# A two-layer decoder trunk: the gates' low-rank projection moved into q and k's matmuls, and u's projection later in the iteration

**Profiler page.** How to read it: one execution, slowest core, us unless ns; L and a number is a source line. 1 busy time by engine, 2 the same in 40 slices (tenths; PEclk the granted TensorE clock), 3 DMA queues, 4 the chain that set the end, 5 groups by cost and what they waited for, 6 DMA issues and landing times.

```text
span 1639.0 us, 29196 instructions; the slowest of 8 cores (1624.5 to 1639.0 us)
## 1 busy us (share of the span) xinstructions
PE 1510.0 (92%) x10240; PEld 885.0 (54%) x10240; DVE 1037.4 (63%) x1452; ACT 760.7 (46%) x1201; POOL 726.8 (44%) x574
## 2 busy tenths in 40 slices
PE   1388999999999999999888999999999999999998
PEld 0266777775444444444335677777444444444457
DVE  5355666657777427999115666765877732888744
ACT  3344555664666315655204555556355530555422
POOL 2274433365777445776515532337444441344301
PEclk9999999999999999999999999999999999999999
DMA  9974320007766536665583000001444442644262
GB/s 273 179 197 94 59 41 15 2 7 155 150 152 153 108 100 132 148 146 116 99 146 84 2 2 2 2 2 28 87 77 77 78 84 38 116 78 78 41 163 117
DMA packets 40077, 148.59 MB, mean 91 GB/s; under 512 B 5248, under 2 KB 5632, under 8 KB 38016
## 3 DMA queue, kind: packets, MB, share of 16 engines
q0 software_dynamic: 26112, 90.27, 32.8%
q1 hardware_dynamic: 13392, 54.10, 10.0%
q10 hardware_dynamic: 432, 2.36, 0.4%
HBM read 228.57 MB, written 8.39 MB: 145 GB/s over the span
## 4 chain that ended last, share of the span: by engine, by line
PE 72%; DVE 11%; DMA 8%; issue 4%; ACT 3%; POOL 1%; DVEq 0%; ACTq 0%; SPq 0%; POOLq 0%
PE ps L874 28%; PE ps L667 15%; PE ps L894 11%; PE ps L676 6%; DVE arena L1396 4%; PE ps L954 3%; DMA arena<-ada_w 3%; DVE arena L1399 3%; DMA arena<-w_down 3%; DMA arena<-w_in 2%; DVE arena L1398 2%; PE ps L837 1%; PE ps L801 1%; PE ps L830 1%; PE ps L662 1%
## 5 line engine op out<-in xcount | busy, mean ns | idle before, releaser
L874 PE MATMUL ps<-arena 128*128 128x512 bf16 x2784 | 604.5, 379 | 3.5 <-DVE arena L1399 3.0
L874 PEld LDWEIGHTS ps<-arena 128*128 128x128 bf16 x2784 | 271.0, 98 | 335.8 <-issue 12.5
L587 POOL TENSOR_TENSOR arena<-arena 128x1024 bf16<-128x1024 f32 x88 | 207.7, 2360 | 276.7 <-ACT arena L1156 276.7
L667 PE MATMUL ps<-arena 128*128 128x384 bf16 (+1 forms) x1792 | 302.9, 322 | 0.3 <-issue 0.3
L1396 DVE SCALAR_TENSOR_TENSOR arena<-ps,arena 128x1023 f32<-128x1023 f32 x176 | 225.0, 1279 | 92.9 <-ACT arena L1148 92.7
L1148 ACT ACTIVATE arena<-ps,arena 128x1024 f32<-128x1024 f32 x176 | 212.7, 1209 | 144.0 <-PE ps L874 143.9
L1399 DVE SCALAR_TENSOR_TENSOR arena<-ps,arena 128x1022 f32<-128x1022 f32 x176 | 224.8, 1277 | 9.4 <-issue 0.2
L667 PEld LDWEIGHTS ps<-arena 128*128 128x128 bf16 x1792 | 172.8, 100 | 89.1 <-issue 4.5
L894 PE MATMUL ps<-arena 128*128 128x512 bf16 x924 | 204.9, 383 | 10.4 <-DMA arena<-w_down 9.8
L1415 DVE SCALAR_TENSOR_TENSOR arena<-ps,arena 128x512 f32<-128x512 f32 (+2 forms) x80 | 50.7, 642 | 227.3 <-PE ps L894 165.7
L894 PEld LDWEIGHTS ps<-arena 128*128 128x128 bf16 x924 | 90.9, 99 | 121.2 <-issue 17.2
(11 more groups left out here) (174 smaller groups left out, 1848.5 us busy)
## 6 DMA issues: line engine op xcount, KB each, us to landing
arena<-w_up POOLq DMA_DIRECT2D x88, 512.0 KB, 5.2
arena<-ada_t SPq DMA_DIRECT2D x48, 512.0 KB, 3.5
arena<-w_down POOLq DMA_DIRECT2D x32, 704.0 KB, 8.4
arena<-w_in POOLq DMA_DIRECT2D x16, 644.0 KB, 26.1
arena<-ada_w SPq DMA_DIRECT2D x16, 512.0 KB, 16.4
arena<-ada_w POOLq DMA_DIRECT2D x32, 256.0 KB, 5.6
outT<-arena SPq DMA_DIRECT2D x7, 1024.0 KB, 3.9
arena<-xT SPq DMA_DIRECT2D x6, 1024.0 KB, 13.1
```

The lines of the kernel that those rows point to most:

```text
L587: g_act.up(e.tensor_tensor(actb[:, j, :], Y[:, j % 2, 0, :], Y[:, j % 2, 1, :], ALU.mult))
L667: ins = e.matmul(ps[bank][:, 0:c1 - c0], hT[:, c // 2 % 2, k, 128 * (c % 2):128 * (c % 2) + 128], Win[:, k, c0:c1], start=(k == 0), stop=( ...
L874: ins = e.matmul(pair(u)[:, 512 * tb:512 * tb + 512], wu[:, J % 3, k, 128 * q:128 * q + 128], src[:, k, :], start=(k == 0), stop=(k == KC ...
```

**Starting point.**

| | before |
|---|---|
| median of 3 runs | 1646.7 us |
| the profiled execution's time | 1640.19 us |
| span of its slowest core | 1639.0 us |
| spans of the 8 cores | 1624.5 to 1639.0 us |
| TensorE busy | 1510.0 us (92%) |
| VectorE busy | 1037.4 us (63%) |
| ScalarE busy | 760.7 us (46%) |
| GpSimd busy | 726.8 us (44%) |
| granted TensorE clock | 0.992 of full |
| TensorE's share of the chain that ended last | 72% |

**Task.**

```python
for l in range(2):
    h = rms_norm(x, norm1_g) * (1 + scale1) + shift1
    proj = h @ w_in                       # 1024 -> 2576 columns
    u_pool, r_q, r_k, r_v, r_g, g_q, g_k, g_v, g_a, g_g = split(proj)
    y_pool = causal_multiscale_pool(u_pool, pool_w, pool_scale)
    # 4 heads of retention: rotary on r_q and r_k, fixed decay, per-head RMS norm
    y_ret = silu(r_g) * head_rms(retention(r_q, r_k, r_v))
    # 4 heads of gated linear attention: g_a has 16 columns
    log_alpha = log_sigmoid(g_a @ gla_wa2 + gla_ba) / 16
    y_gla = silu(g_g) * head_rms(gla(g_q, g_k, g_v, log_alpha)) * gla_norm_g
    x = x + gate1 * (concat(y_pool, y_ret, y_gla) @ w_out)
    h = rms_norm(x, norm2_g) * (1 + scale2) + shift2
    x = x + gate2 * ffn(h)                # gated conv FFN, width 2816
out = rms_norm(x, final_g)
```

**Modification.** The 16 columns of `ga` move next to q and k's in w_in (the host lays out the columns anew), so that one projection of 400 columns makes both, with tokens on partitions. Per chunk, VectorE copies those 16 columns to `gab`, TensorE transposes them into a corner of bank 7, and ScalarE copies the result to gaT. The separate matmuls of `ga` per pair go. The decay's matmul `p_gl` now follows v's second half, `pe_cs` follows the gated q and k's, and u's projection follows the second half of w_out's product. ScalarE's queue has the decay's activations after `a_rs`, and VectorE's has the head sums `v_ss` ahead of the rotary products.

```diff
     def pe_iter(e, l, t):
-        if in_c(t):
-            e.wait_ge(a_ga.sem, 8 * l + c // 2 + 1)
-            e.wait_ge(v_tr.sem, nn(n))
-            p_gl.up(e.matmul(ps[6][:, 0:192], gaT[:, 128 * (c % 2):128 * (c % 2) + 128], wa2b, start=True, stop=True))
...
-            pe_proj(e, c, 256, 640, 5, p_qkr)
-            pe_cs(e, n)
+            pe_proj(e, c, "qkr", 5, p_qkr, 16)
 
             e.wait_ge(a_sgr.sem, n); e.wait_ge(a_sgg.sem, n)
...
-            pe_proj(e, c, 640, 1024, 2)
-            pe_proj(e, c, 1792, 2176, 3, p_v)
-
-            e.wait_ge(a_eb.sem, n + 1)
-            pe_proj(e, c, 0, 256, 6, p_u)
+            pe_proj(e, c, "v0", 2)
+            e.wait_ge(v_gb.sem, n + 1); e.wait_ge(a_ga.sem, n); e.wait_ge(v_yt.sem, nn(g))
+            if in_t(t):
+                e.wait_ge(v_tmp.sem, g + 1)
+            p_ga.up(e.transpose(GA7, gab, ident))
+            pe_proj(e, c, "v1", 3, p_v)
+
+            e.wait_ge(a_ga.sem, n + 1); e.wait_ge(v_tr.sem, nn(n))
+            p_gl.up(e.matmul(ps[6][:, 0:192], gaT[:, 128 * (c % 2):128 * (c % 2) + 128], wa2b, start=True, stop=True))
...
-            pe_proj(e, c, 1408, 1792, 4, p_qkg)
+            pe_proj(e, c, "qkg", 4, p_qkg)
+
+            pe_cs(e, n)
 
         if in_w(t):
...
             pe_wo(e, l, t, 1)
+
+        if in_c(t):
+            e.wait_ge(a_eb.sem, n + 1)
+            pe_proj(e, c, "u", 6, p_u)
...
-        if ga_duo(t) is not None:
...
-            for k in range(KC):
-                ins = e.matmul(ps[5][:, 0:256], Win[:, k, 2176:2304], hT[:, ga_duo(t) % 2, k, :], start=(k == 0), stop=(k == KC - 1))
-            p_ga.up(ins)

     def act_iter(e, l, t):      # p_gl -> a_e1, a_spb and p_cs -> ebn, a_eb stood ahead of a_sqo
...
         if in_c(t):
+            e.wait_ge(p_ga.sem, n + 1); e.wait_ge(p_gl.sem, nn(n - 1))
...
+            a_ga.up(e.copy(gaT[0:16, 128 * (c % 2):128 * (c % 2) + 128], GA7))
+            e.wait_ge(p_gl.sem, n + 1); e.wait_ge(p_cs.sem, n)
+            a_e1.up(e.activation(spb[:, :, 0:48], ps[6][:, 0:192].rearrange("p (h d) -> p h d", h=4), AF.Exp, scale=-1.0))
+            e.wait_ge(a_e1.sem, n + 1)
+            a_spb.up(e.activation(spb[:, :, 0:48], spb[:, :, 0:48], AF.Ln, bias=onec, scale=1.0))
+            e.wait_ge(p_v.sem, n + 1)
+            a_v.up(e.copy(v.rearrange("p (b c) -> p b c", b=2), V23))
+            e.wait_ge(p_cs.sem, n + 1); e.wait_ge(v_qkg.sem, n); e.wait_ge(g_R.sem, nn(n - 1))
+            e.activation(ebn[:, 0:192], ps[6][:, 256:448], AF.Exp, bias=lnscc, scale=1.0)
+            e.activation(ebn[:, 192:384], ps[6][:, 256:448], AF.Exp, scale=-1.0)
+            a_eb.up(e.activation(G[:, c % 2, 2:4], ps[6][:, 448:450], AF.Exp))
             e.wait_ge(p_u.sem, n + 1); e.wait_ge(p_pool.sem, nn(g))
             a_u.up(...)
...
-        if ga_duo(t) is not None:
-            e.wait_ge(p_ga.sem, 8 * l + ga_duo(t) + 1); e.wait_ge(p_gl.sem, nn(n + 1 if in_c(t) else 0))
-            a_ga.up(e.copy(gaT[0:16, :], ps[5][0:16, 0:256]))

     def dve_iter(e, l, t):
...
             v_tmp.up(e.tensor_tensor(tmpR, ps[7][:, 0:384].rearrange("p (q v) -> p q v", q=4), R, ALU.add))
         if in_c(t):
+            e.wait_ge(p_qkr.sem, n + 1); e.wait_ge(p_ga.sem, n)
+            v_gb.up(e.tensor_copy(gab, ps[5][:, 384:400]))
+        if in_t(t):
+            e.wait_ge(a_sqo.sem, g + 1)
+            v_ss.up(e.tensor_reduce(ss, sqO.rearrange("p (h v) -> p h v", h=8), AX.X, ALU.add))
+        if in_c(t):
             pq = ps[5][:, 0:384].rearrange("p (c f i) -> p c f i", c=8, f=2)
...
-        if in_t(t):
-            e.wait_ge(a_sqo.sem, g + 1)
-            v_ss.up(e.tensor_reduce(ss, sqO.rearrange("p (h v) -> p h v", h=8), AX.X, ALU.add))
```

More of the change, by code:

```diff
@@ L95, in host_consts @@
     return _HC["ct"], _HC["cb"]
+WCOL = {}
+_o = 0
+for _nm, _a, _b in (("u", 0, 256), ("qkr", 256, 640), ("ga", 2176, 2192), ("v0", 640, 1024), ("v1", 1792, 2176), ("qkg", 1408, 1792), ("gr", 1024, 1408), ("gg", 2192, 2576)):
+    WCOL[_nm] = (_o, _o + _b - _a, _a, _b); _o += _b - _a
 def host_weights(inp):
     return {
+        "w_in": np.ascontiguousarray(np.concatenate([inp["w_in"][:, :, a:b] for _, _, a, b in WCOL.values()], axis=2)),
         "adaT": np.ascontiguousarray(inp["ada_w"][1].T).reshape(48, 128, 1024),
@@ L114, in host_inputs @@
             "crow": np.ascontiguousarray(inp["c"][b]).reshape(1, D),
-            "ada_w": hw["ada"], "ada_t": hw["adaT"], "w_in": inp['w_in'], "w_out": inp['w_out'], "pool_w": inp['pool_w'],
+            "ada_w": hw["ada"], "ada_t": hw["adaT"], "w_in": hw["w_in"], "w_out": inp['w_out'], "pool_w": inp['pool_w'],
             "gla_wa2": inp['gla_wa2'], "gla_ba": inp['gla_ba'],
@@ L226, in build @@
     spb = CB.alloc(4 * 64 * 4, F32, "p (h d) -> p h d", h=4)
+    gab = CB.alloc(16 * 2, BF16)
     gaT = CB.alloc(256 * 2, BF16)
@@ L341, in build @@
         "a_n2sq a_n2ln a_n2rs a_y a_silu a_osq a_oln a_ors")
-    (v_cst, v_cp, v_lo, v_trig, v_ch, v_mod, v_der, v_zero, v_gc, v_mk, v_x, v_tmp, v_rb, v_rot, v_ss, v_qkg, v_y1, v_y, v_tr, v_h, v_yt,
+    (v_cst, v_cp, v_lo, v_trig, v_ch, v_mod, v_der, v_zero, v_gc, v_mk, v_x, v_tmp, v_rb, v_gb, v_rot, v_ss, v_qkg, v_y1, v_y, v_tr, v_h, v_yt,
      v_n2, v_hal, v_conv, v_dn, v_ob) = sems(
-        "v_cst v_cp v_lo v_trig v_ch v_mod v_der v_zero v_gc v_mk v_x v_tmp v_rb v_rot v_ss v_qkg v_y1 v_y v_tr v_h v_yt "
+        "v_cst v_cp v_lo v_trig v_ch v_mod v_der v_zero v_gc v_mk v_x v_tmp v_rb v_gb v_rot v_ss v_qkg v_y1 v_y v_tr v_h v_yt "
         "v_n2 v_hal v_conv v_dn v_ob")
@@ L372, in st_duo, with h_duo @@
     def st_duo(t): return t // 2 + 2 if t % 2 == 0 and 0 <= t // 2 + 2 < 8 else None
-    def ga_duo(t): return t // 2 + 1 if t % 2 == 0 and 0 <= t // 2 + 1 < 8 else None
+    def h_duo(t): return t // 2 + 1 if t % 2 == 0 and 0 <= t // 2 + 1 < 8 else None
     def n_wo(l, t, b):
@@ L383, in build @@
     Y7 = ps[7][:, 0:384].bitcast(BF16).rearrange("p (i t) -> p i t", i=6)
+    GA7 = ps[7][0:16, 416:480].bitcast(BF16)
     O01 = ps01[:, :].rearrange("p (b c) -> p b c", b=2)[:, :, 0:384]
@@ L398, in sp_adar @@
     def sp_adar(e):
-        e.wait_ge(p_gg.sem, 16); e.wait_ge(p_ga.sem, 8)
+        e.wait_ge(p_gg.sem, 16)
         e.wait_ge(p_n2st.sem, 3); e.wait_ge(g_h2.sem, 2); e.wait_ge(v_n2.sem, 1)
@@ L663, in pe_n2, with pe_proj @@
         p_n2st.up(ins)
-    def pe_proj(e, c, c0, c1, bank, done=None):
+    def pe_proj(e, c, part, bank, done=None, more=0):
+        c0, c1 = WCOL[part][0:2]
+        c1 += more
         for k in range(KC):
@@ L681, in pe_cs @@
         e.wait_ge(a_spb.sem, n + 1)
-        e.matmul(ps[6][:, 192:384], tri, spb[:, :, 0:48], start=True, stop=True)
+        e.matmul(ps[6][:, 256:448], tri, spb[:, :, 0:48], start=True, stop=True)
         for q in range(2):
-            ins = e.matmul(ps[6][:, 384 + q:385 + q], spb[:, 2 * q:2 * q + 2, :], one32, start=True, stop=True)
+            ins = e.matmul(ps[6][:, 448 + q:449 + q], spb[:, 2 * q:2 * q + 2, :], one32, start=True, stop=True)
         p_cs.up(ins)
@@ L697, in pe_iter @@
             p_sc.up(ins)
-        if in_c(t):
-            if t == -1:
-                e.wait_ge(d_small.sem, 96 * (l + 1)); e.wait_ge(v_zero.sem, 1)
-            e.wait_ge(a_ga.sem, 8 * l + c // 2 + 1)
-            e.wait_ge(v_tr.sem, nn(n))
-            p_gl.up(e.matmul(ps[6][:, 0:192], gaT[:, 128 * (c % 2):128 * (c % 2) + 128], wa2b, start=True, stop=True))
         if 13 <= t < 16:
@@ L753, in pe_iter @@
             e.wait_ge(v_x.sem, n_x(l, t - 1, 1))
-            if ga_duo(t - 1) is not None:
-                e.wait_ge(a_ga.sem, 8 * l + ga_duo(t - 1) + 1)
             e.wait_ge(v_rb.sem, n)
-            pe_proj(e, c, 256, 640, 5, p_qkr)
-            pe_cs(e, n)
+            pe_proj(e, c, "qkr", 5, p_qkr, 16)
             e.wait_ge(a_sgr.sem, n); e.wait_ge(a_sgg.sem, n)
@@ L762, in pe_iter @@
                 e.wait_ge(a_n2ln.sem, 8 * l + t - 12)
-            pe_proj(e, c, 640, 1024, 2)
-            pe_proj(e, c, 1792, 2176, 3, p_v)
-            e.wait_ge(a_eb.sem, n + 1)
-            pe_proj(e, c, 0, 256, 6, p_u)
+            pe_proj(e, c, "v0", 2)
[4 more added lines that the diff above has]
+            pe_proj(e, c, "v1", 3, p_v)
+            if t == -1:
+                e.wait_ge(d_small.sem, 96 * (l + 1)); e.wait_ge(v_zero.sem, 1)
+            e.wait_ge(a_ga.sem, n + 1); e.wait_ge(v_tr.sem, nn(n))
+            p_gl.up(e.matmul(ps[6][:, 0:192], gaT[:, 128 * (c % 2):128 * (c % 2) + 128], wa2b, start=True, stop=True))
             e.wait_ge(v_x.sem, n_x(l, t, 0))
@@ L804, in pe_iter @@
             e.wait_ge(a_v.sem, n + 1)
-            pe_proj(e, c, 1024, 1408, 2, p_gr)
+            pe_proj(e, c, "gr", 2, p_gr)
         if in_t(t):
@@ L820, in pe_iter @@
         if in_c(t):
-            pe_proj(e, c, 2192, 2576, 3, p_gg)
-        if ga_duo(t) is not None:
[L824 to L828, removed]
-            for k in range(KC):
```

(19 more changed lines are left out.)

**Effect.** The edit cost 2.4% of the run time.

The changed kernel took 1682.14 us (median of 5 runs) against 1646.7 us (median of 5). The ratio is 1.0235, 95% interval 1.0219 to 1.0251, so it is 2.35% slower, some 38 us. The comparison uses undisturbed runs alone, which is why the ratio and the two medians differ a little.

A forecast was written before the change was run, and what follows sets the result against it. TensorE, 92% busy, was taken to bound the mixing stages. Roughly 10 us gained, 5 spent, and waits of 23 us, 0.5 us in six others and 4 us gave about +25 on 1644, shaded to 1664 us, range 1639 to 1684.

The forecast's parts named there:

- the removal's gain: Taking out the 16 separate gate projections, some 14 us of TensorE's queue, gains roughly 10 us, as much is off the path.
- 16 more columns: In the q and k projection: 16 columns on 256 matmuls cost about 2 us by the 384-column pitch.
- 32 transposes: On TensorE, the new transposes of the gate columns cost 2 to 3 us in all.
- the terms for u's place: With u projected later: about 0.5 us from square and pooled copy, and 4 us in all waiting for the exponentials.
- ten places: Five two-chunk rounds per layer where w_out's product waits for ScalarE; only the copy's 0.25 us goes, about 3 us.
- the other six: The six of sixteen removed projections outside those rounds where w_out's product waits for ScalarE: about 7 us gained.
- wait 0.85 us for VectorE on even iterations: TensorE reaches the gate transpose at 2.65 us, VectorE's hT and tmpR end at 3.4 us; about 0.85 us idle.
- the decay's matmul 0.6 us behind it: ScalarE's copy to gaT queues behind the sum of squares and two small activations: another 0.6 us on even iterations.
- delay the square and the pooled copy: With u projected later, a 1.92 us square and the pooled copy end about 0.5 us after TensorE wants them.
- wait for the exponentials: First iterations have no w_out product ahead of u and wait about 1.2 us each, 4 us in all.
- The sum of +25 us: All gains, costs and new waits together, on some 1644 us, before shading down to the predicted 1664 us.

**Why the direction was right and the size too small.**

In what follows an iteration t handles one chunk of 128 tokens, and its length runs from one causal-mask product to the next, as a median over the cores.

**The cause.** The change made the kernel 2.35% slower, some 38 us of 1643, because its new order puts TensorE's in-order queue behind two results of other engines that come too late, and because the two small matmuls that it puts between long ones (the transpose of the gate columns and the decay's matmul) take more of the queue than their columns. With u's projection moved forward by six matmuls of w_out's product and VectorE's build of hT moved behind the scaled head outputs, the changed kernel took 1655.26 us in place of 1682, a ratio of 1.0081 to the kernel before where it had been 1.0235: 25.3 of the 38.6 us are those two waits. About 13 us stay. They are what the two small matmuls and slower starts of the layers cost, less what the removed matmuls gave; this part is read from the traces and no run isolates it.

**Of the removal's gain, 5 us were said to be spent on 16 more columns (2 us) and 32 transposes (2 to 3 us). This is the term that failed.** In the kernel with both waits taken out, the first and the second projection of an iteration (q and k's, v's first half) start 1.35 us apart where a projection takes 1.30, so the columns cost 0.05 us, as forecast. Around the transpose the next two starts are 1.55 us apart, again where one projection takes 1.30: 0.25 us in every iteration, 8 us in all where 2 to 3 were forecast. Around the decay's matmul it is 1.42 to 1.93 us in layer 1 (t = 2 to 14, mean 1.54), so 0.24 us more than a projection, where the prediction booked nothing but a wait on even iterations; at its old place it had held the queue for 0.08 us in an odd iteration. Scaled to 32 chunks the three give some 17 us, 15 net of the old place: an estimate from these medians. With 15 in place of 5 the prediction's own sum is 35 us, close to the measured 38. That closeness is partly luck, as the terms for u's place below had the wrong sizes.

**The removal was said to gain about 10 us: 0.25 us in each of ten places, where TensorE waits for ScalarE anyway (table load, copy of the gate projection, logarithm), and 7 us in the other six.** In sum that held, though the reason given for the six did not. From the matmuls that mix the pooled channels to the next iteration's products of keys and values, where the removed matmuls had stood, TensorE's queue became 0.44 to 0.58 us shorter at t = 2 to 10, 1.4 to 1.5 at t = 0 and 2.0 at t = 12: 11.7 us over 14 of the 16 places, of which the decay's matmul, moved elsewhere, explains 1.1. The matmuls alone were worth nothing: with seven eighths of them taken out of the kernel before and ScalarE's copy kept, the time stayed, at a ratio of 1.0004 (0.9993 to 1.0014), as 0.77 us left each even iteration and came back in the next as a longer wait for that copy (1.19 us where it had been 0.42). The gain came with the copy: before, the decay's matmul waited 1.29 us for it at t = 13 of layer 1, and after the change that wait is gone; one of 0.51 us for a gate's activation stands there instead. So the places at t = 0 and 12 waited for ScalarE too, which the prediction had not counted. After the change w_out's product still waits for the logarithm, ten times for 10.1 us in all, which is why ten of the places gave so little. No run took out the copy alone, so what it would give by itself is not shown.

The Trainium skill, on the page "ScalarE activation tables: per-element evaluation and per-set limits", section "What a function is on this engine", puts one table load at 1283 ns; this trace agrees, with 1.28 us for each. One such load is the largest piece of the chain between two iterations: copy and logarithm take 0.35 and 0.46 us.

**The transpose of the gate columns was said to wait 0.85 us for VectorE on even iterations, and the decay's matmul 0.6 us behind it.** Right in kind: 0.90 us in the trace of the changed kernel, because VectorE builds hT (2.67 us) and adds tmpR ahead of the copy. With hT built later the kernel took 1667.35 us, a ratio of 1.0149, so this wait and what hangs on it cost 14.1 us; the prediction had about 17 for the two (twelve times 1.45). The even iteration t = 4 of layer 1 fell by 1.27 us, the odd one behind it by nothing.

**u's projection was said to delay the square and the pooled copy, and to wait for the exponentials in the first iterations.** It missed the larger part. The transposes of q and k write the whole bank that holds u, so they wait until ScalarE has copied it, and only the pooling matmuls (0.44 us) now lie between. From the start of u's last matmul to the transposes, 1.1 us pass in most iterations, with a wait of 0.43 us, and 1.4 us at t = 10 of layer 1 (last matmul begun at about 1099.6 us, copied from 1100.28, transposes from 1101.01 on). That wait is in all 32 iterations, 15.7 us in the trace of the changed kernel, and in none before. The prediction does not name it. With u six matmuls earlier the kernel took 1669.54 us, 12.7 us less; in the kernel before, u's late place alone made it 17.6 us slower (ratio 1.0107). The delay by the square and the pooled copy, forecast at 0.5 us, shows as 0.1 us between the transposes of q and k and the mixing of the pooled channels (2.19 us where it was 2.08), as TensorE has by then waited for u's copy. The wait for the exponentials, forecast at 1.2 us each and 4 us in all, measured 1.05 us, six times, 6.3 us. The prediction had some 13 us for all that hangs on u's place, so it came near in sum by terms of the wrong sizes, and that is luck.

The Trainium skill, on the page "PSUM — Partial Sum Buffer", section "PSUM bank collisions raise a hardware error", asks to guard PSUM by bank and quadrant and not by address. In this kernel the transposes overlap u's columns anyway, so no run here shows the rule by itself. By that rule the kernel holds u's projection back until the exponentials have read other columns of the same bank.

**The sum of +25 us was shaded down to +17.** The reason given, that each wait is a difference of two estimated ends, cuts both ways and was no reason to go down. The one end that can be compared directly was good to 0.05 us (0.85 forecast, 0.90 measured at the transpose of the gate columns). The step took 8 us off a sum that was already too small.

**The remaining 13 us** are placed but not explained to the end. With u earlier and hT later in one kernel, the iteration t = 4 of layer 1 is 0.11 us longer than before (17.59 against 17.48 us) and t = 5 0.66 us (17.53 against 16.87). Both are 0.6 to 0.7 us longer between q and k's projection and the pooling, where the two small matmuls stand, and the even one has 0.5 us back from the removal. At t = 12, where the removal gave 2.0 us, the iteration is 0.30 us shorter than before (16.31 against 16.61). Issuing both small matmuls twice added only 3.6 us, so what costs is the first one in its place behind waits, or something else, and not its columns; the cause stays open. Some 5 us of the rest are in layer 1 (262.1 against 256.8 over t = 0 to 14) and 2 in layer 0. At the starts of the layers, 13.1 and 12.4 us from the first projection to the first causal-mask product became 15.1 and 14.1. What lies ahead of those first projections is 1.6 and 4.2 us longer too, but it is also 1.8 and 2.4 us longer in the kernel with one eighth of the gate projection, whose total time did not change. That the change puts VectorE's head sums ahead of the rotary products was not tested by itself; in the trace of the changed kernel the wait at the transposes of q and k is put down to the copy of u in all 32 iterations, and never to VectorE.

**What to carry to other kernels.**

Before counting removed matmuls as time, look at what ends the next wait. A stretch that another engine's chain closes gives nothing back while that chain stays, and gives more than the matmuls where the chain shortens with them. So a test must take out all that the change takes out: the run that removed only the matmuls showed 0 us, and matmuls and copy together gave 0.4 to 2.0 us per place. Price a small matmul between long ones by the distance of its neighbours' starts (0.25 us here for a transpose) and not by its columns. When work moves later in an in-order queue, measure the distance to its first reader: from the producer's last matmul through the other engine's copy to the reader took 1.1 to 1.4 us here, and less work than that between them became a wait in every iteration. A result that is wanted by TensorE also needs its maker's queue looked at, as one 2.66 us operation ahead of a 0.17 us copy cost 14 us over the kernel.

**What the runs showed of the hardware that was not expected.**

- 112 matmuls of 256 columns, about 12 us of TensorE's queue with the engine 92% busy, were worth nothing that could be measured (1.0004, 0.9993 to 1.0014) while ScalarE's copy behind them stayed. Where the copy went too, TensorE's queue became 0.4 to 2.0 us shorter at each place, more than the 0.9 us of the matmuls at t = 0 and 12.
- A single transpose of 16 weight columns between two projections stretched the distance of its neighbours by 0.25 us (the start before it to its own 0.256 us, and 0.155 us on to the next, where neighbours follow each other in 0.163), in all 32 chunks of the kernel with both waits taken out, yet issuing it and the decay's matmul a second time added 3.6 us in 32 chunks, 0.11 us for the two.
- Two waits about 8 us apart in the same queue behaved as independent: 12.7 and 14.1 us alone, 25.3 together.
